# ScalarE's order in two attentions: the next map's exponential and the copies of turned probabilities

## The edit

In each step of both loops ScalarE takes the exponential of map i+1 first and then makes the copies of map i-1. In the second attention ScalarE makes the high half of the second weight unit of the output projection at step 3 instead of step 1, and GpSimd its low half after map 5 instead of at map 1.

```diff
--- before.py
+++ after.py
@@ -733,8 +733,8 @@
             for m in LATE:
                 if "latent" in m:
                     widest(m)
-                    if m["i"] < 2:
-                        low_halves(UNIT["wout2"] + m["i"], UNIT["wout2"] + m["i"] + 1)
+                    if m["i"] == 0:
+                        low_halves(UNIT["wout2"], UNIT["wout2"] + 1)
                 elif m.get("mode") == "hold":
                     pool.wait_ge(first_sums, m["h"] + 1)
                     for q in range(NT):
@@ -747,6 +747,8 @@
                         ap = prob_of(m, q)
                         ins = pool.tensor_scalar(ap, ap, stat(m, WT)[:, q:q + 1], None, ALU.mult)
                     ins.then_inc(mem_half, 1)
+                if m["i"] == 5:
+                    low_halves(UNIT["wout2"] + 1, UNIT["wout2"] + 2)
                 if diff_tile(LATE, m["i"] - 3) is not None:
                     newton(diff_tile(LATE, m["i"] - 3))
             low_halves(UNIT["wout2"] + 2, NPOS)
@@ -880,27 +882,31 @@
             def attention(name):
                 maps, pts = GROUP[name]
                 A = ATT[name]
+                def copies(i):
+
+                    if not 0 <= i - 1 < len(maps) or maps[i - 1].get("mode") == "hold":
+                        return
+                    m = maps[i - 1]
+                    if name == "late" and m["y"]:
+                        act.wait_ge(A["pv"], m["y"])
+                    if name == "ab" and m["n"] > 2:
+                        act.wait_ge(A["pv"], m["n"] - 2)
+                    if name == "ab" and i - 1 == 1:
+                        act.wait_ge(A["pv"], 1)
+                    pt = turned_slot(name, m)
+                    for g, qs in enumerate(m["groups"]):
+                        act.wait_ge(A["turned"], m["t0"] + g + 1)
+                        for q in [q for q in qs if q <= 4]:
+                            for to, src in turned_aps(m, pt, q):
+                                ins = act.activation(to, src, ACT.Copy)
+                        ins.then_inc(A["p_hi"], 1)
+
                 for i in range(-1, len(maps) + (3 if name == "late" else 2)):
                     tile = diff_tile(maps, i - 5)
                     if tile is not None:
                         act.wait_ge(dm_root, tile + 1)
                         act.activation(YSQ.rearrange("p (g e) -> p g e", g=8), SS[:, 8:16, None].broadcast_to([P, 8, 64]),
                                        ACT.Copy).then_inc(dm_rstd, 1)
-                    if 0 <= i - 1 < len(maps) and maps[i - 1].get("mode") != "hold":
-                        m = maps[i - 1]
-                        if name == "late" and m["y"]:
-                            act.wait_ge(A["pv"], m["y"])
-                        if name == "ab" and m["n"] > 2:
-                            act.wait_ge(A["pv"], m["n"] - 2)
-                        if name == "ab" and i - 1 == 1:
-                            act.wait_ge(A["pv"], 1)
-                        pt = turned_slot(name, m)
-                        for g, qs in enumerate(m["groups"]):
-                            act.wait_ge(A["turned"], m["t0"] + g + 1)
-                            for q in [q for q in qs if q <= 4]:
-                                for to, src in turned_aps(m, pt, q):
-                                    ins = act.activation(to, src, ACT.Copy)
-                            ins.then_inc(A["p_hi"], 1)
                     if name == "ab" and i == 1:
                         act.wait_ge(gelu_t, 1)
                         act.activation(FX[:, 7, 0:256], PS[:, 2, 0:256], ACT.Copy).then_inc(gelu_copied, 1)
@@ -941,7 +947,7 @@
                                 else:
                                     used(tail("ukv"))
                                 act.activation(whole(LV[tk]), PS[:, (4, 5, 6, 7)[tk], :], ACT.Copy).then_inc(vm_hi, 1)
-                        if name == "late" and i == 1:
+                        if name == "late" and i == 3:
                             stream(UNIT["wout2"] + 1)
                         if name == "late" and i == mla[6]["i"]:
                             act.wait_ge(A["scores"], maps[i]["g0"])
@@ -953,6 +959,7 @@
 
                             act.wait_ge(A["biased"], m["g0"])
                             bias_load(m["bias"] + 1)
+                    copies(i)
                     if name == "late" and i == DIFF_AT[1] + 6:
                         act.wait_ge(dm_lo, 2)
                         act.dma_start(YT, r_keep).then_inc(r_in, 16)
```

## The computation

```python
# first block, "ab": 8 windowed heads with a sink, then 8 heads with compressed, selected and windowed keys
logits = jnp.einsum('bqgrd,bkgd->bgrqk', qb, kb) * scale + bias
probs = jax.nn.softmax(jnp.concatenate([logits, sink_col], axis=-1), axis=-1)[..., :span]
out = jnp.einsum('bgrqk,bkgd->bqgrd', probs, vb)
...
# second block, "late": 8 latent heads, 4 differential heads (two maps each), 4 heads over 256 memory tokens
p = jax.nn.softmax(sc, axis=-1)
a = p[:, :, 0] - lam * p[:, :, 1]
return jnp.einsum('bhqk,bkhd->bqhd', a, v)
```

## Where the time went without the edit

| | |
|---|---|
| median of 3 runs | 1070.48 us (1066.06 to 1072.07) |
| profiled execution | 1074.25 us, span 1072.3 us |
| TensorE busy | 1019.6 us, 95% of the span |
| VectorE, ScalarE, GpSimd busy | 598.5, 533.3, 413.9 us |
| mean granted TensorE clock | 0.979 |
| first attention | about 115 to 290 us of the span |
| second attention | about 915 to 1030 us of the span |

### One profiled run, no edit

One profiled execution on the slowest core, in us unless ns is written; L12 is line 12 of the kernel. 1 busy time (PEld: TensorE's weight loads), 2 busy tenths in 40 slices (PEclk: granted clock), 3 DMA queues, 4 the chain that ended last, 5 costly groups with the idle time before them and its releaser, 6 DMA issues.

```text
span 1072.3 us, 14972 instructions
## 1 busy us (share of the span) xinstructions
PE 1019.6 (95%) x5118; PEld 833.3 (78%) x5118; DVE 598.5 (56%) x1305; ACT 533.3 (50%) x1090; POOL 413.9 (39%) x235
## 2 busy tenths in 40 slices
PE   6999999999999999999999999999999989987798
PEld 3779888788778788888888888778887778755677
DVE  4547466988455566454544544433234989675432
ACT  5434565878434344444444443543334265886721
POOL 2446422000144444444444444414444244454432
PEclk9899999999999999999999999999999989997799
DMA  7564322111124322223232224242352224342123
GB/s 256 183 163 156 100 80 74 42 49 41 41 98 138 118 98 83 95 98 98 98 98 98 98 98 138 99 138 99 107 187 92 76 79 138 87 111 79 50 79 117
DMA packets 38810, 111.86 MB, mean 104 GB/s; under 512 B 5235, under 2 KB 8563, under 8 KB 38067
## 3 DMA queue, kind: packets, MB, share of 16 engines
q1 hardware_dynamic: 28572, 87.60, 25.1%
q10 hardware_dynamic: 8584, 18.89, 5.5%
q0 software_dynamic: 1600, 4.66, 1.2%
HBM read 100.25 MB, written 7.96 MB: 101 GB/s over the span
## 4 chain that ended last, share of the span: by engine, by line
issue 49%; PE 24%; POOL 14%; DVE 6%; ACT 4%; DMA 2%; POOLq 0%; ACTq 0%; DVEq 0%
POOL WLO L674 13%; PE PS L1892 6%; PE PS L1893 6%; PE PS L1894 6%; PE PS L2083 2%; DMA RAW<-wstream 1%; PE PS L2064 1%; ACT HF L902 1%; DMA X<-xT 1%; PE PS L2259 1%; POOL PB L742 1%; ACT WHI L766 1%; ACT PB L929 1%; DVE FX L1696 1%; DVE FX L1692 0%
## 5 line engine op out<-in xcount | busy, mean ns | idle before, releaser
L674 POOL TENSOR_TENSOR WLO<-RAW,WHI 128x1024 fp32r<-128x1024 f32 x147 | 355.8, 2421 | 578.0 <-ACT WHI L766 577.9
L766 ACT ACTIVATE WHI<-RAW 128x1024 fp32r<-128x1024 f32 x154 | 162.8, 1058 | 273.7 <-PE PS L1894 250.9
L1892 PE MATMUL PS<-HHI,WHI 128*128 128x512 f32 x648 | 256.9, 396 | 11.8 <-DVE HLO L1287 9.4
L1893 PE MATMUL PS<-HLO,WHI 128*128 128x512 f32 x648 | 253.8, 392 | 0.0
L1894 PE MATMUL PS<-HHI,WLO 128*128 128x512 f32 x648 | 253.7, 392 | 0.0
L1892 PEld LDWEIGHTS PS<-HHI,WHI 128*128 128x128 f32 x648 | 122.8, 189 | 41.6 <-issue 13.3
L1892 PE MATMUL PS<-BHI,WHI 128*128 128x512 f32 x368 | 145.6, 396 | 3.6 <-POOL WLO L674 2.0
L1894 PE MATMUL PS<-BHI,WLO 128*128 128x512 f32 x368 | 143.4, 390 | 0.0
L1893 PE MATMUL PS<-BLO,WHI 128*128 128x512 f32 x368 | 143.4, 390 | 0.0
L1894 PEld LDWEIGHTS PS<-HHI,WLO 128*128 128x128 f32 x648 | 122.5, 189 | 26.0
L1893 PEld LDWEIGHTS PS<-HLO,WHI 128*128 128x128 f32 x648 | 122.7, 189 | 25.4 <-issue 0.8
(11 more groups left out here) (333 smaller groups left out, 1486.8 us busy)
## 6 DMA issues: line engine op xcount, KB each, us to landing
RAW<-wstream SPq DMA_DIRECT2D x154, 512.0 KB, 3.2
X<-xT ACTq DMA_DIRECT2D x4, 512.0 KB, 9.5
BF<-wstream POOLq DMA_DIRECT2D x2, 1024.0 KB, 7.1
BG<-wstream POOLq DMA_DIRECT2D x2, 1024.0 KB, 7.1
bias_b<-bias_rows ACTq DMA_DIRECT2D x2, 1024.0 KB
FX<-bias_b ACTq DMA_DIRECT2D x8, 256.0 KB, 2.7
X<-xT ACTq DMA_DIRECT2D x8, 256.0 KB, 3.6
x_keep<-X ACTq DMA_DIRECT2D x2, 1024.0 KB, 7.5
```

Source lines behind the costliest of these rows:

```text
L674: pool.tensor_tensor(WLO[:, s, :], RAW[:, s, :], WHI[:, s, :].bitcast(F), ALU.subtract).then_inc(split_lo, 1)
L766: act.activation(WHI[:, c % 2, :], RAW[:, c % 2, :], ACT.Copy).then_inc(split_hi, 1)
L1892: pe.matmul(dst, a[0], b[0], start=first, stop=False, **kw)
L1893: pe.matmul(dst, a[0], b[1], start=False, stop=False, **kw)
```

## Timing with the edit

Change in run time: +1.0%.

The changed kernel takes 1080.88 us in the median (1079.14 to 1082.96), the kernel before 1070.48 us beside it (1066.06 to 1072.07). A fourth run of the kernel before was disturbed, took 2260.71 us and is left out. The ratio is 1.0104, 95% interval 1.0077 to 1.0130: about 11 us slower. The profiled execution of the kernel before is 3.8 us above its median, so the two traces differ by 8.7 us only.

A forecast was written before the change was run, and what follows sets the result against it. First attention bound by TensorE (59.08 of 60 us busy), second by each map's ring from scores to values; -4.5 - 1 + 2 + 1 = about -3 us gave 1067 us, 1059 to 1075 in 8 of 10 cases.

The forecast's parts named there:

- 2 us back for later copies in the second attention: Second attention: TensorE waits for copies before the values five times, 9.7 us; some grow about 1 us each, +2 us.
- The next exponential is mostly ready: Second attention: ScalarE stands 16.5 us in 14 waits for turned maps, while the next exponential could mostly run.
- Gain of 3 to 6 us from earlier exponentials of held maps: Second attention, before held maps: taking copies out of the exponential's chain saves 1.6 us each time, 3 to 6 us.
- 1 us more from memory maps and clock: Memory maps and a slightly better clock: perhaps 1 us gained.
- 1 us lost in the first attention: First eight maps: two probability buffers hold the next exponential until the map two back is turned; copies trail, +1 us.
- The rival on the other side, 1077 us: Ring through copies: five waits grow 9.6 us, exponentials gain 2 or 3; near 1077 us. Slower by over 0.5%: 0.20.

## Looking back

### Why the prediction was wrong

The prediction was 1067 us, 1059 to 1075, and called the change a small gain; measured were 1080.88 us, about 11 us slower than before.

**The main cause.** In the second attention TensorE multiplies two maps, a pair, with the values at once, and it does so as soon as ScalarE has copied the turned map that ends the pair. The change puts an exponential ahead of exactly these copies. Kernels that differ only in the order at these maps show what it costs. With the exponential first there the kernel took 1084.64 us instead of the 1071.2 of the kernel before, timed beside it (the second attention's other copies first in both), and 1078.06 instead of 1067.35 (its other copies last in both, and the weight unit moved): 13.4 and 10.7 us lost. TensorE's waits for copies before the values rose from 9.7 to 22.1 us and from 3.1 to 12.1. At the maps that begin a pair the same swap gained 6.8 us (1084.64 to 1077.81) and 9.0 us (1076.4 to 1067.35). Both together, the new order in the second attention alone, cost 6.6 us (1.0062); the first attention adds 3.1 us (1.0029) and the moved weight unit about 1 us.

**2 us back for later copies in the second attention.** This was the step that failed. The direction was right and the term was mis-sized: I took 2 us, and the runs showed 10.7 to 13.4. I let some of five waits grow by 1 us each; at the pair-ending maps taken alone they grew by 9.0 to 12.4 us. In the changed kernel this does not meet the eye, as the gain at the other maps hides it, and the waits grew by 2.3 us only (9.7 to 12.0). I also counted waits alone. The matmuls behind them ran at half the clock more often: the values' busy time grew from 20.4 to 23.9 us, with eight matmuls at 3.25 instead of 1.72 us. How much of the loss is waiting and how much is clock, no run separates. The Trainium skill, in "TensorE: Matmul & The Clock Gate", section "HAM oscillation — how this bites in real kernels", describes such a loss for waits on DMA: a wait before each burst of matmuls brings the clock down again, so that the burst starts slow. The traces here agree in part. In the changed kernel the first two pairs of values follow waits of 2.08 and 2.27 us and run at the half clock; in the kernel before, values behind a wait of 2.29 us ran at the full clock.

**"The next exponential is mostly ready" while ScalarE waits for turned maps.** This premise made the loss look small, and it was wrong too. ScalarE stood 16.5 us for turned maps before, and I took it that an exponential could be done in that time. In the changed kernel it stands 5.5 us for turned maps and 18.0 us for the bias ahead of exponentials, against 6.7 us before. ScalarE runs in program order, and at the new place the bias is often not there yet: in the first attention it waited 1.38 us for a bias, the last 0.8 us with a whole turned map ready, and copied at 155.26 us of the span instead of 152.05. The Trainium skill says of the engine, in "TensorE: Matmul & The Clock Gate", section "Architectural detail: the array is 16× 32×32, not 1× 128×128", that the queues of ScalarE and VectorE are strictly first in, first out. With that the trace agrees: the copies did not pass the waiting exponential.

**Gain of 3 to 6 us from earlier exponentials of held maps, and 1 us more from memory maps and clock.** A gain of this kind exists and is larger than predicted, 6.8 to 9.0 us, at the maps that begin a pair. Part of it is as predicted: with the exponential first at these maps alone, GpSimd's product for the first held map starts 26.7 us after TensorE's last turning ahead of the attention instead of 29.2. Part was not foreseen: the copies of a pair's two neighbouring maps then follow each other with no exponential between, and TensorE's waits before the values fall from 9.7 to 3.1 us. In the changed kernel the product starts later than before instead, 30.3 us after that turning: VectorE does the next map's bias before it takes the held map's reciprocal, and that bias waits for scores that stand on TensorE behind the values, which wait for copies. And the clock did not get better: its mean over the stretch of the second attention fell from 0.88 to 0.83.

**1 us lost in the first attention.** The reason given, that a map's exponential can't start before the map two back is turned while there are two buffers, is what the trace shows at map 2. The size was off: the new order in the first attention alone cost 3.1 us (1.0029). Besides the 0.9 us at map 3's turning, TensorE turned maps 9 and 10 later by another 0.9 and 1.4 us.

**The rival on the other side, 1077 us.** It let each of five waits grow by a whole exponential, 9.6 us in all, against 2 or 3 us of gain. It named the right thing, a ring through the copies, and its loss was near the 10.7 to 13.4 us measured at the pair-ending maps. That it came so near the second attention's total (1077.81 us measured for its order alone) is in part luck, as its loss and its gain were both too small and the errors cancelled. It left out the first attention's 3.1 us and the clock.

**The moved weight unit.** The prediction had no term for it. In the old order it costs 4.7 us alone (1.0044), with the values busy 25.8 instead of 20.4 us; in the new one about 1 us, which the intervals do not tell from nothing. It is not the cause of the change's loss, but it was wrong to pass over it.

### What to carry to other kernels

Idle time before an instruction on an in-order engine is not free time for the one behind it: look at what that one waits for, and at who waits for the one that is overtaken. Of two pieces of work on such an engine the one with the waiting consumer on the critical engine goes first, and this may differ from step to step: here the same swap gained 7 to 9 us at the maps that begin a pair and lost 11 to 13 us at those that end one. So choose the order step by step, and where a change has two signs, time the parts alone. When TensorE's waits get longer, add what the matmuls behind them cost at the lower clock.

### What the runs showed of the hardware that was not expected

A wait of about 2 us ahead of the same matmuls was followed once by the full clock (2.29 us, eight matmuls in 1.73 us) and in the changed kernel by half of it (2.08 us, then 3.25 us; 2.27 us, then 3.26 us), so the length of one wait does not tell the clock behind it. And the making of one weight unit moved by a few steps (1.06 us of ScalarE's work, 2.36 us of GpSimd's) cost 4.7 us (interval 2.5 to 7.0), though TensorE's waits for copies in the second attention stayed at 9.7 us in total: the values were busy 5.4 us longer.
